# Hybrid decoder trunk on one core: earlier issue of two expert loads, and a first gather split by expert blocks

## The chip, the cores and the metric

The kernel runs on one core of a Trainium2 chip. The metric is the device time of one execution in microseconds, lower is better; the time of a version is the median of its runs. The profile and the trace are of one further execution. PE is the engine for matrix products (TensorE), DVE is VectorE, ACT is ScalarE, POOL is GpSimd; SP issues the transfers (DMA). "L1182" is line 1182 of the kernel before. All data are fp32, so each product of the program stands in the trace as two MATMUL records, each with a weight load (LDWEIGHTS, row "PEld") of its own.

## The reference, cut to what matters

Two layers, each of a mixer, a cross attention and a mixture of experts; 256 tokens of 1024 channels. The part that matters here is the last:

```python
def hier_moe(hn, ...):          # 4 groups of 8 experts, each 1024 -> 256 -> 1024
    g_sel = argmax(t @ w_group + b_group)             # one group for each token
    top_v, top_i = top_k(e_in_group, 2)               # two experts inside it
    for g in range(4):
        hid = silu(t @ w_gate_e[g]) * (t @ w_up_e[g]) # for the 8 experts of the group
        hid = hid * combine[:, g, :, None]
        out = out + einsum('nef,efd->nd', hid, w_down_e[g])
```

`h` becomes `h + CrossAttn(...)` and then `h + hier_moe(norm(h))`.

## The kernel before, in words

**Order of work.** Every engine walks the same hand-written list of stages (`make_order`) for each layer and then runs the expert passes. A stage that fills a PSUM bank is a job; the engine that empties the bank is fixed, and a bank comes back after eight jobs. PE, DVE, ACT and SP are each strictly in program order, and wait for one another by semaphores.

**Before the experts.** The stages at the end of a layer's list are: the query products of the cross attention (`cq`, L897), its scores and values (L1093, L1106), the output product (`co`, L847, four tiles: two token tiles by two halves of the channels), the transposes of the new `h` (`hX`, L821), the router's product (`router`, L1176) with a chain of small operations on DVE behind it (`route`), and the ranks (`rank`, `count`; small products at L1156 to L1167), which number the tokens of each expert. Tokens come in two tiles of 128, called tile 0 and tile 1. For tile 1 the router's product stands in two pieces: the first half of the channels behind `hX`, the second half behind two of the early gather's products.

**The gather.** A pass takes one group: 8 experts with 32 slots each, so 256 slots. `sel` is a 0/1 matrix of tokens by slots; `xg` (gathered tokens, channels in the partitions) is the product of `xn` with `sel`, summed over both token tiles, times the norm's gain. There are 8 channel blocks. The stationary operand is a view of `xn` that takes every eighth channel:

```python
xn_eighth = xn[:, :, :].rearrange("p t (q c) -> p t c q", c=KC)
```

In the first pass of a layer the products of tile 0 are made early, before tile 1 is ranked (stages `early` on PE at L1182, `half` on ACT, which copies the banks to `xg`, scaled). After the rank of tile 1 its eight products follow, and DVE adds the scaled banks to `xg` (L2161). One product moves 256 columns, all slots.

**An expert pass.** It has two blocks (b) of four experts. For a block, PE makes the gate products (i = 0) and the up products (i = 1) at L1228 from the ring `wring`, ACT takes the silu (L1523), DVE the product of the two (L2184), PE transposes it (L1249), ACT copies that (L1527), PE makes the down products (L1267) and scatters them back to tokens (L1284), and DVE adds to `h` (L2193). The first pass also gathers for the second one in its block 1 (`gather_both`, L1182).

**Loads.** SP issues in this order for the first pass: the down rows `xs`, `scr` and `ga` (2048 KB each) once the last values product (`xpv`, L1106) is made; the gate weights of block 0 (4096 KB, ring slots of `cq`); the up weights of block 0 in two halves, one behind each half of `co`; the down rows `qq`; and then the gate weights of block 1 in two halves. The first of these two may be issued only when PE has used half of block 0's gate weights, as they go into the same place. The up weights of block 1 wait in the same way for the up products of block 0, and each pass after that follows.

Of the kernel before, what the change touches and what calls it, by code (L numbers as in the profile page):

```python
# [87 lines left out]
def make_order():  # L88
# [16 lines left out]
    for m in range(len(PAIRS) + 2):  # L105
# [19 lines left out]
        if m >= 6:  # L125
# [151 lines left out]
def trunk(nc, x, mem, w_in, w_ssd_o, w_attn_o, w_out, w_cq, w_ckv, w_co, w_group, w_router,  # L277
          w_gate, w_up, w_down, params, consts, gain_final, out):
    with ExitStack() as ctx:
# [221 lines left out]
        half_s = sem("tile_0_gathered")  # L501
# [9 lines left out]
        half_rdy = sem("tile_0_gathered_x_ready")  # L511
# [21 lines left out]
        out_s = sem("stored")  # L533

# [57 lines left out]
        def _(sp):  # L592
# [77 lines left out]

            def experts(l, u, g, down_ahead=(), opening=False):

                for b in range(NB):
                    for i in range(PARTS):
# [25 lines left out]
                        filled(sp, l, last_job(NCH - W_SLOTS + 2 * i + 1))  # L700
                        settle(sp)
                        sp.wait_ge(gu_s, u * (PARTS * NB) + (PARTS * b + i + 1))
                        settle(sp)
                        src = (w_gate, w_up)[i][l, g, b * BE:(b + 1) * BE].rearrange("j (p k) n -> p j (k n)", p=P)
                        sp.dma_start(up_part[i][:, :, :], src).then_inc(up_part_in[i], 16)
# [5 lines left out]
            for l in range(DEPTH):  # L711
# [22 lines left out]

                filled(sp, l, JOB[(("xpv", 3), 0)])
# [3 lines left out]
                down(l, before, 0, 0, 0)  # L739
# [75 lines left out]
        def _(pe):  # L815
# [91 lines left out]
            def stage(l, st):  # L907
# [226 lines left out]
                elif kind == "early":  # L1134
# [6 lines left out]
                    for c in range(a, b):  # L1141
                        if c == 4:
                            all_drained(pe, l, [JOB[(("co", 1), 1)], JOB[(("hX", 1, 1), 0)]])
                        ins = gather(FIRST_GATHER, c, 0, True, True)
                        if c % 2:
                            ins.then_inc(half_s, 1)
# [37 lines left out]

            def gather_both(cs):

                for c in cs:
                    gather(GATHER, c, 0, True, False)
                    ins = gather(GATHER, c, 1, False, True)
                    if c % 2:  # L1190
                        ins.then_inc(gat_s, 1)

            def expert_pass(u, spared, opened=False, early_rows=False):

                x = xg_ahead if early_rows else xg
# [10 lines left out]
                if opened:  # L1206

                    drained(pe, l, max(k for k in range(NJ) if OWNER[k] == "dve"))
                    drained(pe, l, max(k for k in range(NJ) if OWNER[k] == "act"))
                for b in range(NB):  # L1210
                    for i in range(PARTS):
# [7 lines left out]
                        for k in range(KC):  # L1219
                            if halved and k == KC // 2:  # L1220
                                pe.wait_ge(up_part_in[i], (u * NB + (b + 1)) * 16)
                            if b == 0 and i == 0 and k % 4 == 0:
# [9 lines left out]
                        ins.then_inc(gu_s, 1)  # L1232
                        if opened and b == 1:
# [6 lines left out]
                        if b == 0 and i == 0:  # L1240
                            pe.wait_ge(sel_rdy, u * 2 + 2)
                            for n in range(NB):
# [4 lines left out]
                    pe.wait_ge(hid_s, u * NB + (b + 1))  # L1247
                    for k in range(2):
# [55 lines left out]
        def _(act):  # L1304
# [12 lines left out]
            def stage(l, st):  # L1317
# [174 lines left out]
                elif kind == "half":  # L1492
                    i = st[1]
                    act.wait_ge(half_s, l * len(FIRST_GATHER) + i + 1)
                    for c in (2 * i, 2 * i + 1):
                        ins = nc.scalar.activation(xg[:, c, :], bank[FIRST_GATHER[i]][:, (c % 2) * E * S:(c % 2 + 1) * E * S],
                                                   ACT.Copy, scale=prm_ffn[:, c:c + 1])
                    ins.then_inc(half_rdy, 1)
                elif kind == "router":
# [15 lines left out]

            def expert_pass(u, opened=False, ahead=False):
                for i in () if opened or ahead else (1, 3):
                    gathered(u, xg, i)
                for b in range(NB):
# [3 lines left out]
                    nc.scalar.activation(sil[:, b, :], bank[b][:, 0:F], ACT.Silu).then_inc(sil_s, 1)  # L1523
                    if opened and b == 1:
# [32 lines left out]
        def _(dve):  # L1557
# [588 lines left out]

            def expert_pass(u, g, first_of=None, ahead=False):
                keys = cols(rt, R_KY, TT, G * E)[:, :, bass.ds(g * E, E)]
                within = cols(rt, R_WI, TT, G * E)[:, :, bass.ds(g * E, E)]
                if first_of is not None:  # L2150

                    select(1, keys[:, 1, :]).then_inc(sel_rdy, 1)
                    dve.nop().then_inc(kt_rdy, 1)
                    count_rows(first_of)
                    dve.wait_ge(rt_exp, first_of * TT + 2)
                    slot_weights(1)
                    for i in range(KC // 2):
                        dve.wait_ge(half_rdy, first_of * len(FIRST_GATHER) + i + 1)
                        dve.wait_ge(gat_s, u * 5 + (i + 1))
                        for c in (2 * i, 2 * i + 1):  # L2160
                            ins = V.scalar_tensor_tensor(xg[:, c, :], bank[FIRST_GATHER[i]][:, (c % 2) * E * S:(c % 2 + 1) * E * S],  # L2161
                                                         prm_ffn[:, c:c + 1], xg[:, c, :], ALU.mult, ALU.add)
                        ins.then_inc((xgv_rdy, xga_rdy)[i % 2], 1)
# [13 lines left out]
                for b in range(NB):  # L2177
                    if first_of is not None and b == 1:
# [3 lines left out]
                        gathered(u + 1, xg_ahead, 0)  # L2182
# [106 lines left out]
```

## Time and profile before

| what | before |
|---|---|
| median of 3 runs | 1504.54 us (1503.9 to 1504.69) |
| profiled execution | 1505.97 us, of which its span 1504.2 us |
| PE busy | 1382.0 us (92%) |
| DVE busy | 845.4 us (56%) |
| ACT busy | 385.9 us (26%) |
| DMA on the chain that ended last | 16%, of it `ga` down rows 13% |
| granted PE clock, mean | 0.974 |

Busy shares are means over stages with different limits. The expert passes lie at about 533 to 749 us (layer 0) and 1276 to 1496 us (layer 1). The chain of waits names the work that ended last at each moment; "PEld" rows are weight loads, which run beside the products.

### The profile page before, as it was taken

Reading aid. Unit: us, or ns where it says so; the run is one execution under the profiler, and the core shown is the slowest. Engines: PE = TensorE matmul, PEld = TensorE weight load, DVE = VectorE, ACT = ScalarE, POOL = GpSimd, SP = SyncE. Lnnn points to the kernel's source line nnn. Section 1 sums busy time; section 2 is a strip of 40 time slices with the busy share of each in tenths; the row PEclk is TensorE's granted clock in tenths of the full one; section 3 lists DMA queues with packets and bytes.
Section 4 is the critical chain, followed back from the end, with each engine's and each line's share of the span. In section 5 each row is a group of like instructions: output and inputs, shape, how many; then the busy total and the mean of one; then the engine's idle time right before and its main releaser. Section 6 shows DMA issues by size and latency. Waiting matters only on the chain.

```text
span 1504.2 us, 23997 instructions
## 1 busy us (share of the span) xinstructions
PE 1382.0 (92%) x9670; PEld 1099.4 (73%) x9670; DVE 845.4 (56%) x1613; ACT 385.9 (26%) x875; POOL 70.0 (5%) x65
## 2 busy tenths in 40 slices
PE   8999999999999998767799999999999999978675
PEld 7888888899999564424388888889999996534242
DVE  5477878795875342112265878787958643322022
ACT  2222567421112121001122235675110022111001
POOL 0000420000000000000000014100000000000000
PEclk9999999999999999989999999999999999998997
DMA  9434443353661799999963455433346609999995
GB/s 312 166 119 176 168 157 111 113 196 113 224 228 57 286 398 420 416 415 415 382 220 129 152 182 182 141 113 141 113 174 216 219 13 383 397 403 415 416 418 237
DMA packets 119262, 358.56 MB, mean 238 GB/s; under 512 B 12016, under 2 KB 14448, under 8 KB 103792
## 3 DMA queue, kind: packets, MB, share of 16 engines
q1 hardware_dynamic: 118608, 354.93, 62.1%
q8 instruction: 78, 1.28, 0.4%
q0 software_dynamic: 544, 2.10, 0.4%
q14 instruction: 32, 0.26, 0.1%
HBM read 355.89 MB, written 1.11 MB: 237 GB/s over the span
## 4 chain that ended last, share of the span: by engine, by line
PE 79%; DMA 16%; DVE 3%; issue 1%; SPq 1%; ACT 0%; DVEq 0%; POOL 0%; POOLq 0%; ACTq 0%
PE bank L897 21%; PE bank L900 18%; PE bank L866 13%; DMA ga<-in_w_down_e 13%; PE bank L847 5%; PE bank L1228 4%; PE bank L1182 4%; PE bank L821 3%; DMA wring<-in_w_up_e 2%; PE bank L1284 2%; PE bank L1017 2%; PE bank L1267 1%; PE bank L1106 1%; PE bank L1093 1%; PE bank L1042 1%
## 5 line engine op out<-in xcount | busy, mean ns | idle before, releaser
L866 PE MATMUL bank<-hT,wring 128*128 128x256 f32 x896 | 196.2, 380 | 0.0
L866 PEld LDWEIGHTS bank<-hT,wring 128*128 128x128 f32 x896 | 169.3, 190 | 23.9 <-issue 0.7
L1228 PE MATMUL bank<-wring,big 128*32 128x256 f32 x1536 | 102.8, 427 | 34.8 <-DMA wring<-in_w_up_e 23.7
L1228 PEld LDWEIGHTS bank<-wring,big 128*32 128x32 f32 x1536 | 52.7, 122 | 83.2 <-DMA wring<-in_w_up_e 26.5
L2193 DVE TENSOR_TENSOR h<-bank,h 128x512 f32<-128x512 f32 x64 | 44.2, 691 | 123.0 <-PE bank L1284 123.0
L2184 DVE TENSOR_TENSOR big<-bank,big 128x256 f32<-128x256 f32 x16 | 6.8, 424 | 147.8 <-ACT big L1523 147.8
L1784 DVE SCALAR_TENSOR_TENSOR scr<-bank,prm,scr 128x255 f32<-128x255 f32 (+1 forms) x144 | 62.7, 477 | 46.8 <-ACT scr L1350 44.0
L897 PE MATMUL bank<-hT,wring 128*128 128x128 f32 x736 | 86.9, 276 | 0.8 <-DVE btok L1641 0.8
L897 PEld LDWEIGHTS bank<-hT,wring 128*128 128x128 f32 x736 | 84.2, 192 | 3.4 <-issue 2.1
L1182 PE MATMUL bank<-big,xn 128*128 128x256 f32 x256 | 72.0, 439 | 12.0 <-DVE big L2095 12.0
L1315 ACT ACTIVATE ga<-bank 128x256 f32<-128x256 f32 x48 | 18.4, 383 | 247.8 <-PE bank L897 173.1
L897 PE MATMUL bank<-big,wring 128*128 128x128 f32 x704 | 80.9, 275 | 0.0
L1182 PEld LDWEIGHTS bank<-big,xn 128*128 128x128 f32 x256 | 65.6, 335 | 20.2 <-DVE big L2095 15.4
L897 PEld LDWEIGHTS bank<-big,wring 128*128 128x128 f32 x704 | 79.9, 192 | 0.1
L900 PE MATMUL bank<-wring,hT 128*128 128x256 f32 x336 | 77.1, 379 | 0.0
L900 PE MATMUL bank<-wring,xn 128*128 128x256 f32 x320 | 72.3, 379 | 0.0
L900 PEld LDWEIGHTS bank<-wring,hT 128*128 128x128 f32 x336 | 63.5, 190 | 11.0 <-issue 2.9
L900 PEld LDWEIGHTS bank<-wring,xn 128*128 128x128 f32 x320 | 60.6, 190 | 11.6 <-issue 3.8
L1284 PE MATMUL bank<-big 128*128 128x512 f32 x128 | 63.0, 624 | 0.1
L1611 DVE TENSOR_TENSOR wring<-wring 128x1024 f32<-128x1024 f32 (+1 forms) x44 | 59.5, 1353 | 1.2
L1523 ACT ACTIVATE big<-bank 128x256 f32<-128x256 f32 x16 | 6.1, 383 | 207.0 <-PE bank L1228 207.0
L847 PE MATMUL bank<-wring,qq 128*128 128x512 f32 x128 | 56.9, 595 | 0.0
(368 smaller groups left out, 2322.4 us busy)
## 6 DMA issues: line engine op xcount, KB each, us to landing
wring<-in_w_in SPq DMA_DIRECT2D x68, 1024.0 KB, 7.2
wring<-in_w_gate_e SPq DMA_DIRECT2D x14, 4096.0 KB, 20.3
wring<-in_w_up_e SPq DMA_DIRECT2D x14, 4096.0 KB, 22.4
wring<-in_w_ssd_o SPq DMA_DIRECT2D x16, 1024.0 KB, 6.5
wring<-in_w_ckv SPq DMA_DIRECT2D x16, 1024.0 KB, 7.3
scr<-in_w_down_e SPq DMA_DIRECT2D x8, 2048.0 KB, 26.9
ga<-in_w_down_e SPq DMA_DIRECT2D x8, 2048.0 KB, 29.9
qq<-in_w_down_e SPq DMA_DIRECT2D x8, 2048.0 KB, 25.3
```

The lines of the kernel that those rows point to most:

```text
L821: ins = nc.tensor.transpose(b[:, i * P:(i + 1) * P], src, ident)
L847: ins = nc.tensor.matmul(bank[bank_of(job)][:, 0:width], src[:, k, t * P:(t + 1) * P], wring[:, SLOT[c], k, 0:width], start=i == 0, stop=i ...
L866: ins = nc.tensor.matmul(bank[bank_of(job)][:, i * SEQ:(i + 1) * SEQ], wring[:, SLOT[c], k, m:m + P], src[:, k, :], start=n == 0, stop=n = ...
L897: ins = nc.tensor.matmul(b[:, i * P:(i + 1) * P], w[:, j, i * P:(i + 1) * P], x[:, j, :], start=j == 0, stop=j == k - 1)
L900: ins = nc.tensor.matmul(b[:, 0:HALF_W], x[:, j, :], w[:, j, :], start=j == 0, stop=j == k - 1)
L1017: ins = nc.tensor.matmul(bank[bank_of(job)][:, i * SP_:(i + 1) * SP_], mm_[:, (n + 1) % 2, i * P:(i + 1) * P], xdt[:, n % 2, i * SP_:(i + ...
L1182: return nc.tensor.matmul(bank[banks[c // 2]][:, (c % 2) * E * S:(c % 2 + 1) * E * S], xn_eighth[:, k, c, :], sel[:, k, :], start=start, s ...
L1228: ins = nc.tensor.matmul(bank[b][j * S:(j + 1) * S, i * F:(i + 1) * F], x[:, k, e:e + S], up_part[i][:, j, k * F:(k + 1) * F], start=k == ...
L1284: nc.tensor.matmul(bank[6 + n][:, :], selT[:, b, k * P:(k + 1) * P], yg[:, n * NCOL:(n + 1) * NCOL], start=True, stop=True).then_inc(sct_s, 1)
L1611: V.tensor_tensor(out, a, b, ALU.subtract).then_inc(wsum_rdy, 1)
L1784: ins = V.scalar_tensor_tensor(conv[:, m % 2, i, k:SEQ], b[:, i * SEQ:(i + 1) * SEQ - k], prm[:, w:w + 1], conv[:, m % 2, i, k:SEQ], ALU.m ...
L2193: V.tensor_tensor(hh, bank[6 + n][:, :], hh, ALU.add).then_inc(add_s, 1)
```

## The change

SP issues the first down rows (`xs`) and the first gate weights behind the last query product and ahead of the wait for the values product. The router of tile 1 is finished ahead of the rest of the early gather, and ACT's two exponentials for it get a stage of their own (`exps`). The first pass's gather is made by expert blocks: one product moves the 128 columns of one block, and tile 0 and tile 1 are summed in PSUM; nothing is copied between them (`half` and its semaphores go away). Block 0 of tile 1 is gathered ahead of the gate products, block 1 behind the up products of block 0. DVE scales four of the channel blocks and ACT the other four, for each block of experts.

```diff
-    o += [("part", ("co", 0), 1), ("router", 0), ("open", ("co", 1), 1), ("xn2", 0), ("hX", 1, 0), ("rank", 0)]
-    o += [("part", ("co", 1), 1), ("early", 0, 1), ("hX", 1, 1), ("early", 1, 3), ("half", 0), ("xn2", 1), ("half", 1),
-          ("half", 2), ("router", 1), ("half", 3)]
-    o += [("early", 3, 6), ("rank", 1), ("count",), ("early", 6, 8)]
+    o += [("part", ("co", 0), 1), ("router", 0), ("open", ("co", 1), 1), ("exps", 0), ("xn2", 0), ("hX", 1, 0), ("rank", 0)]
+    o += [("part", ("co", 1), 1), ("early", 0, 2), ("hX", 1, 1), ("router", 1), ("xn2", 1), ("early", 2, 12), ("exps", 1)]
+    o += [("rank", 1), ("count",), ("early", 12, 16)]
...
+                filled(sp, l, last_job(CHUNK[(("cq", 1), 0)]))
+                settle(sp)
+                down(l, before, 0, 0, 0)
+                up(l, before, 0, 0, 0)
                 filled(sp, l, JOB[(("xpv", 3), 0)])
...
-                down(l, before, 0, 0, 0)
...
+            def first_gather(c, b, t):
+                return nc.tensor.matmul(first_gathered(c, b), xn_eighth[:, t, c, :], sel[:, t, b * P:(b + 1) * P],
+                                        start=t == 0 and c % 4 == 0, stop=t == 1 and c % 4 == 3)
...
                     for c in range(KC):
-                        pe.wait_ge(half_rdy, l * len(FIRST_GATHER) + c // 2 + 1)
-                        ins = gather(FIRST_GATHER, c, 1, True, True)
+                        ins = first_gather(c, 0, 1)
...
+                        if opened and b == 0 and i == 1:
+                            for c in range(KC):
+                                ins = first_gather(c, 1, 1)
+                                if c % 2:
+                                    ins.then_inc(gat1_s, 1)
...
+                    if opened and b == 0:
+                        pe.wait_ge(xgv1_rdy, l * 2 + 2)
+                        pe.wait_ge(xga1_rdy, l * 2 + 2)
...
+                if opened:
+                    act.wait_ge(gat_s, u * 5 + 4)
+                    for i in (2, 3):
+                        scale_first(i, 0).then_inc(xga_rdy, 1)
...
+                    if opened and b == 0:
+                        act.wait_ge(gat1_s, l * len(FIRST_GATHER) + 4)
+                        for i in (2, 3):
+                            scale_first(i, 1).then_inc(xga1_rdy, 1)
```

The place in PE's list between the last `co` product and the gate products of block 0 stood before so (L847 `co`, L1182 gather, L821 transposes, L1176 router, L1158 to L1167 rank and count, L1228 gate):

```order
L847 MATMUL bank<-wring,qq 128x512 x4
L1182 MATMUL bank<-big,xn 128x256
L821 MATMUL bank<-cst,h 128x128 x4
L1176 MATMUL bank<-btok,hT 128x36 x4
L1182 MATMUL bank<-big,xn 128x256 x2
L1176 MATMUL bank<-btok,hT 128x36 x4
L1182 MATMUL bank<-big,xn 128x256 x3
L1158 MATMUL bank<-rt,cst 128x32
L1163 MATMUL bank<-rt,cst 128x32
L1167 MATMUL bank<-rt,cst 128x32
L1182 MATMUL bank<-big,xn 128x256 x10
L1228 MATMUL bank<-wring,big 32x256 x32
```

With the change the same place reads (L859 `co`, L1197 gather, L833 transposes, L1186 router, L1168 to L1177 rank and count, L1244 gate):

```order
L859 MATMUL bank<-wring,qq 128x512 x4
L1197 MATMUL bank<-big,xn 128x128 x2
L833 MATMUL bank<-cst,h 128x128 x4
L1186 MATMUL bank<-btok,hT 128x36 x8
L1197 MATMUL bank<-big,xn 128x128 x10
L1168 MATMUL bank<-rt,cst 128x32
L1171 MATMUL bank<-rt,cst 128x32
L1173 MATMUL bank<-rt,cst 128x32
L1177 MATMUL bank<-rt,cst 128x32
L1197 MATMUL bank<-big,xn 128x128 x12
L1244 MATMUL bank<-wring,big 32x256 x32
```

The router's eight products now stand together, and 24 gather products of 128 columns take the place of 16 of 256.

In the first pass PE's list went from the up products of block 0 straight to the transposes; now (L1244 up, L1197 gather, L1275 transposes, L1297 down, L1314 scatter):

```order
L1244 MATMUL bank<-wring,big 32x256 x32
L1197 MATMUL bank<-big,xn 128x128 x8
L1275 MATMUL bank<-cst,big 128x128 x2
L1297 MATMUL bank<-xs,big 32x512 x8
L1297 MATMUL bank<-scr,big 32x512 x8
L1314 MATMUL bank<-big 128x512 x4
L1244 MATMUL bank<-wring,big 32x256 x32
```

The eight products of block 1 and tile 1 stand between the up products and the transposes.

SP's list from the last `co` weights on stood before so:

```order
L616 DMA wring<-in_w_co 128x4x512 x4
L669 DMA xs<-in_w_down_e 128x4x1024
L669 DMA scr<-in_w_down_e 128x4x1024
L669 DMA ga<-in_w_down_e 128x4x1024
L705 DMA wring<-in_w_gate_e 128x4x2048
L684 DMA wring<-in_w_up_e 128x2x2048 x2
L669 DMA qq<-in_w_down_e 128x4x1024
L697 DMA wring<-in_w_gate_e 128x4x1024 x2
L705 DMA wring<-in_w_up_e 128x4x2048
```

and with the change:

```order
L620 DMA wring<-in_w_co 128x4x512 x4
L673 DMA xs<-in_w_down_e 128x4x1024
L682 DMA wring<-in_w_gate_e 128x4x2048
L673 DMA scr<-in_w_down_e 128x4x1024
L673 DMA ga<-in_w_down_e 128x4x1024
L697 DMA wring<-in_w_up_e 128x2x2048 x2
L673 DMA qq<-in_w_down_e 128x4x1024
L710 DMA wring<-in_w_gate_e 128x4x1024 x2
L682 DMA wring<-in_w_up_e 128x4x2048
```

The gate weights of block 0 moved ahead of `scr` and `ga`; from the up halves on the list is the same.

## Rows read from the trace of the kernel before

**Rows 1.** Windows: us; PE, PEld, DVE, ACT, POOL busy; clock, DMA share, GB/s

```profile
484.00:498.00 14.00, 13.75 (x88) 11.21 (x87) 5.32 (x11) 3.22 (x11) 0.00 (x0) 1.00 0.01 2
500.00:502.00 2.00, 2.00 (x6) 0.92 (x5) 0.13 (x1) 0.00 (x0) 0.00 (x0) 1.00 0.95 274
540.00:542.00 2.00, 2.00 (x44) 1.18 (x38) 1.76 (x11) 0.00 (x0) 0.00 (x0) 1.00 0.67 236
542.00:544.00 2.00, 2.00 (x33) 1.09 (x28) 1.49 (x8) 0.00 (x0) 0.00 (x0) 1.00 0.70 236
550.00:740.00 190.00, 144.06 (x1298) 72.93 (x1294) 34.88 (x68) 18.64 (x40) 0.00 (x0) 0.92 1.02 416
```

**Rows 2.** Timeline of SP's issues, layer 0: start us, us, what

```profile
499.02 0.37 SPq L669 DMA_DIRECT2D xs<-in_w_down_e  x1
...
516.97 9.68 SPq L684 DMA_DIRECT2D wring<-in_w_up_e  x2
526.75 0.42 SPq L669 DMA_DIRECT2D qq<-in_w_down_e  x1
540.81 2.10 SPq L697 DMA_DIRECT2D wring<-in_w_gate_e  x2
...
559.66 0.37 SPq L705 DMA_DIRECT2D wring<-in_w_gate_e  x1
...
585.34 0.37 SPq L705 DMA_DIRECT2D wring<-in_w_gate_e  x1
```

**Rows 3.** Chain of waits, 470 to 600 us: start us, us, what

```profile
477.18 5.36 PE bank L897 x48
...
528.52 1.14 PE bank L1182 x4
529.66 0.83 PE bank L1176 x8
...
533.02 0.19 DVE rt L2070
...
533.25 0.41 PE bank L1163 x2
...
533.89 4.96 PE bank L1182 x20
538.84 3.59 PE bank L1228 x64
...
543.02 3.64 PE bank L1228 x64
```

**Rows 4.** Timeline of weight loads near the gather, layer 0

```profile
528.33 0.55 PEld L1182 LDWEIGHTS bank<-big,xn 128*128 128x128 f32 x2
...
533.25 0.30 PEld L1163 LDWEIGHTS bank<-rt,cst 128*128 128x128 f32 x2 [0.92 <-DVE rt L2070]
...
533.69 4.85 PEld L1182 LDWEIGHTS bank<-big,xn 128*128 128x128 f32 x20
```

**Rows 5.** The page's groups of loads: busy us, mean ns of one

```profile
L897 PEld LDWEIGHTS bank<-hT,wring 128*128 128x128 f32 x736 | 84.2, 192 | 3.4 <-issue 2.1
...
L1182 PEld LDWEIGHTS bank<-big,xn 128*128 128x128 f32 x256 | 65.6, 335 | 20.2 <-DVE big L2095 15.4
```

**Rows 6.** Timeline around the first pass, layer 0

```profile
529.22 0.84 ACT L1496 ACTIVATE big<-bank,prm_ffn 128x256 f32<-128x256 f32 x2 [1.09 <-PE bank L1182]
...
546.68 0.38 ACT L1523 ACTIVATE big<-bank 128x256 f32<-128x256 f32 x1 [9.48 <-PE bank L1228]
...
548.49 1.92 PE L1267 MATMUL bank<-xs,big 128*32 128x512 f32 x16 [0.47 <-ACT big L1527]
...
555.88 3.66 PE L1228 MATMUL bank<-wring,big 128*32 128x256 f32 x64
...
565.17 3.66 PE L1228 MATMUL bank<-wring,big 128*32 128x256 f32 x64 [1.49 <-DMA wring<-in_w_up_e]
```

**Rows 7.** Windows, layer 1, second pass's first gate products

```profile
1328.00:1336.00 8.00, 7.17 (x124) 3.96 (x116) 1.93 (x5) 0.38 (x1) 0.00 (x0) 1.00 0.94 357
```

More of the change, by code:

```diff
@@ L698, in experts @@
                             continue
[L700 to L705, printed above, removed]
+                        if not (opening and b == 0):
+                            up(l, u, g, b, i)
                     for i in range(2):
@@ L1141, in stage @@
                     for c in range(a, b):
-                        if c == 4:
+                        if c == KC:
                             all_drained(pe, l, [JOB[(("co", 1), 1)], JOB[(("hX", 1, 1), 0)]])
-                        ins = gather(FIRST_GATHER, c, 0, True, True)
-                        if c % 2:
-                            ins.then_inc(half_s, 1)
+                        first_gather(c % KC, c // KC, 0)
                 elif kind == "rank":
@@ L1206, in expert_pass @@
                 if opened:
-                    drained(pe, l, max(k for k in range(NJ) if OWNER[k] == "dve"))
-                    drained(pe, l, max(k for k in range(NJ) if OWNER[k] == "act"))
+                    all_drained(pe, l, [JOB[(("hX", 1, 1), 0)], JOB[(("hX", 1, 1), 1)], JOB[(("router", 1), 0)]])
                 for b in range(NB):
@@ L1221, in expert_pass @@
                                 pe.wait_ge(up_part_in[i], (u * NB + (b + 1)) * 16)
-                            if b == 0 and i == 0 and k % 4 == 0:
+                            if opened and b == 0 and i == 0 and k % 4 == 0:
+                                pe.wait_ge((xgv_rdy, xga_rdy)[k // 4], u * 2 + 2)
+                            elif b == 0 and i == 0 and k % 4 == 0:
                                 pe.wait_ge(xgv_rdy, u * 2 + (k // 4 + 1))
@@ L1241, in expert_pass @@
                             pe.wait_ge(sel_rdy, u * 2 + 2)
+                            if opened:
+                                drained(pe, l, JOB[(("rank", 1), 0)])
                             for n in range(NB):
@@ L1247, in expert_pass @@
                     pe.wait_ge(hid_s, u * NB + (b + 1))
+                    if opened and b == 0:
+                        drained(pe, l, JOB[(("count",), 0)])
                     for k in range(2):
@@ L1491, in stage @@
                                                    bank[bank_of(job)][:, 0:nh * P].rearrange("p (h t) -> p h t", t=P), ACT.Copy), job)
[L1492 to L1499, printed above, removed]
+                elif kind == "exps":
                     t = st[1]
@@ L1514, in gathered, with scale_first @@
                 ins.then_inc(xga_rdy, 1)
+            def scale_first(i, b):
+                for c in (2 * i, 2 * i + 1):
+                    ins = nc.scalar.activation(xg[:, c, b * P:(b + 1) * P], first_gathered(c, b),
+                                               ACT.Copy, scale=prm_ffn[:, c:c + 1])
+                return ins
             def expert_pass(u, opened=False, ahead=False):
+                if opened:
+                    act.wait_ge(gat_s, u * 5 + 4)
+                    for i in (2, 3):
+                        scale_first(i, 0).then_inc(xga_rdy, 1)
                 for i in () if opened or ahead else (1, 3):
@@ L2145, in gathered, with scale_first @@
                 ins.then_inc(xgv_rdy, 1)
+            def scale_first(i, b):
+                for c in (2 * i, 2 * i + 1):
+                    ins = V.tensor_scalar(xg[:, c, b * P:(b + 1) * P], first_gathered(c, b),
+                                          prm_ffn[:, c:c + 1], None, ALU.mult)
+                return ins
             def expert_pass(u, g, first_of=None, ahead=False):
@@ L2153, in expert_pass @@
                     dve.nop().then_inc(kt_rdy, 1)
+                    dve.wait_ge(gat_s, u * 5 + 2)
+                    for i in (0, 1):
+                        scale_first(i, 0).then_inc(xgv_rdy, 1)
                     count_rows(first_of)
@@ L2156, in expert_pass @@
                     slot_weights(1)
[L2157 to L2163, printed above, removed]
                     V.tensor_scalar(keys, keys, -float(S), None, ALU.add)
@@ L2182, in expert_pass @@
                         gathered(u + 1, xg_ahead, 0)
+                    if first_of is not None and b == 0:
+                        dve.wait_ge(gat1_s, first_of * len(FIRST_GATHER) + 2)
+                        for i in (0, 1):
+                            scale_first(i, 1).then_inc(xgv1_rdy, 1)
                     dve.wait_ge(sil_s, u * NB + (b + 1))
```

15 lines of the change are left out of this document (13 added, 2 removed).

## Prediction, on record before the changed kernel ran

> **What bounds the kernel now.** I read the page's chain of waits first: PE carries most of it, and DMA 16%, almost all of that in the expert passes. So I went to the stage that the change touches with the windows view. From 550 to 740 us the transfers run at 416 GB/s with a DMA share of 1.02 [rows 1], that is without a gap: from there on the layer ends when its bytes have come, whatever PE does. Before the passes it is the other way round: from 484 to 498 us almost nothing is moved, and the stream starts in the window from 500 us, at 274 GB/s [rows 1]. SP's timeline shows why: the first issue is at 499.02 us [rows 2]. 274 of 416 GB/s is 1.3 of 2 us, so bytes flow 1.7 us after an issue. There is one gap in the stream: two windows at 236 GB/s between 540 and 544 us [rows 1], 1.7 us lost. It ends with the issue at 540.81 us [rows 2], the first gate half of block 1, which waits until PE has made half of the gate products that start at 538.84 us [rows 3]. So what sets the end of a layer is: when PE reaches the first gate products, then whether SP's later issues come before the queue is empty. The chain from 528 to 539 us is PE, then DVE's routing, then PE's gather of 20 records in 4.96 us, without a transfer in it [rows 3].
>
> **The earlier loads.** The query products end at 477.18 + 5.36 = 482.5 us [rows 3], so `xs` and the gate weights (6.29 MB, 15.1 us at 416 GB/s) are issued some 16 us earlier and have landed by about 499.5 us. But nothing else moves up with them. `scr` and `ga` (4.19 MB, 10.1 us) flow from 500.7 to 511; the first up half still waits for `co` and is issued at 516.97, and `qq`, behind the second half, at 526.75 us [rows 2]. These last 4.19 MB are in by about 538.5 us, some 3 us sooner than before, and then the queue is empty: all buffers are full, and the next issue is the one that waits for PE's gate products. PE did not wait for any of these bytes before (the only wait of the first pass is 1.49 us at 565.17 us, for the up weights of block 1 [rows 6]). So I cost this edit at nothing; its cover is that PE is later than the bytes, and it turns into a gain only as far as PE reaches the gate products earlier.
>
> **The router of tile 1.** Four gather records (1.14 us) stood between its halves [rows 3] and go behind it. The copies that the second half needs end as the first half does. So the routing chain starts and ends 1.1 us earlier: its flag, which came with 533.02 + 0.19 = 533.2, comes at about 532.1 us [rows 3].
>
> **The gather by blocks.** This is the term that decides. A product of 128 columns needs as many weight loads as one of 256, so tile 0 and tile 1 together go from 32 records to 64. What does one cost? With ordinary weights, 48 records of 128 columns took 5.36 us, 0.112 each [rows 3]. But the gather's weights take every eighth channel. Two ordinary loads took 0.30 us, and as one is recorded with 0.192 they follow at 0.11; two gather loads took 0.55 us, one is recorded with 0.335, and they follow at 0.215; the burst of 20 took 4.85 us, (4.85 - 0.335)/19 = 0.238 each [rows 4, 5]. The pair stood behind a product of 36 columns only, so the 0.215 is the load's own. Halving the columns then saves next to nothing: a record costs between 0.215 and 0.24, and 0.112 is the other end if the load were not what binds. I take 0.23, between the two rows with this very load.
>
> The Trainium skill speaks on both sides. "TensorE: Matmul & The Clock Gate", section "LDWEIGHTS (loading the stationary operand)", gives a load as the number of columns over 1.2, about 107 ns for 128, and names nothing else; the ordinary loads agree at 0.11, the gather's do not. "SBUF — State Buffer", section "Door 1: The DMA port swizzle (why `[64,N]` ≈ `[32,N]`)", says that SBUF has 16-byte lines and that every access that crosses to a new one pays; a step of eight fp32 values does so each time, and 0.215 against 0.11 agrees. By the first page the sum is that of the first rival below, by the second it is mine.
>
> **Sum up to the gate products (layer 0).** The router ends at about 529.2. Ten early products, 20 records, take 4.6 us, until 533.8; the routing is done at 532.1, so DVE now waits for PE. Four small records of 0.11 later the rank of tile 1 starts at 534.25 where it started at 533.25 [rows 3]: +1.0. Behind it stand 8 early records (1.84 us) where there were 4 (0.99, at 4.96/20): +0.85. Tile 1 of block 0 is 16 records either way: 3.68 against 3.97, -0.3. The gate products start about 1.6 us later, at 540.4. The scaling hides: DVE's four blocks lie behind PE's last eight records, and ACT's four lie behind the first half of the gate products (1.8 of 3.59 us [rows 3]); two scaled copies of 256 columns took 0.84 us [rows 6], so one of 128 lies between 0.21 and 0.42, I take 0.31, four are 1.25. Uncovered, those would be 1.25 us more. So the gate half of block 1 is issued 1.6 us later, at 542.4, and bytes flow from 544.1.
>
> **Sum in the first pass.** Up products ended at 543.02 + 3.64 = 546.66 and the down products began at 548.49 [rows 3, 6]. Now the up products end at 548.3, and 16 gather records (3.68 us) follow, until 551.9. ACT starts its four scalings 0.4 later (as after the gather before), needs 1.25, then copies the transposed hidden rows (0.4, like the silu's 0.38 [rows 6]): the down products start at 554.0, 5.5 us later than before. Everything on PE behind them moves along, so the gate products of block 1 move from 555.88 [rows 6] to 561.4, and the issue of the next pass's gate weights from 559.66 [rows 2] to 565.2, with bytes from 566.9. Is the queue empty by then? Gate and up weights of block 1 are 8.39 MB, 20.1 us: before, 540.81 + 1.7 + 20.1 = 562.6, and bytes of the next issue were ready at 561.4, in time by 1.2 us; now 544.1 + 20.1 = 564.2, a new gap of 2.7 us. The stream of the second pass starts at 566.9 instead of 562.6: **+4.3 us a layer**. After that PE is later by about the same (its up products of block 1 waited for data until 565.17 [rows 6] and now start near 569.5), so the issue at 585.34 [rows 2] finds the same backlog, and the rest of the layer, bound by bytes, is shifted as a whole. With 0.215 the same sum gives +3.3, with 0.24 +4.9.
>
> Both layers run the same list: 8.6 us. Layer 1 had one more gap, 357 instead of 416 GB/s over 8 us [rows 7], 1.1 us, which a PE that waits less may or may not repeat; I take half off. The profiled execution had 1505.97 us with a span of 1504.2, 1.4 over the median; the shift is added to the median: 1504.5 + 8.0 = **1512.5 us**.
>
> **Rivals.**
> 1. *The load does not bind at 128 columns* (0.112 a record). Then the early products end before the routing, the rank starts 1.1 earlier, the gather takes 1.8 instead of 3.97 us, and the gate products start at 536.0, 2.8 earlier; the block-1 gather adds 1.8, the down products start 0.8 earlier, and a gap of 0.8 appears ahead of the second pass: -2.0 a layer, 1500.5 us. It decides below about 0.16 a record. For it: the row of L897. Against: the spacing of 0.215 behind a product of 36 columns. 11 in 100.
> 2. *No second gap.* Only the 1.6 us at the gate products count: 1507.7 us. That needs the down products to be late by under 2.9 us instead of 5.5, which 3.7 us of gather ahead of the transposes speak against. 10 in 100.
> 3. *The lead is kept*: the 15 us of bytes moved early come off the end, 1474 us. Against it are the full buffers: the issue at 540.81 follows PE. 3 in 100.
> 4. *A load costs its whole record*, 0.335: the gate products are 6.2 us late, the second pass 10.6 a layer, 1526 us. The burst's 0.238 speaks against it. 4 in 100.
>
> **Chances.** Mine 72 in 100, with its own range 1509 to 1515.5 (0.215 to 0.24 with ACT's copies at 0.42, layer 1's gap kept or not). A measurement of this kernel tells about 0.2%, 3 us, from no change. Faster: rivals 1 and 3, 14. Slower: mine, rival 4 and a little over half of rival 2, 81. The rest, 5, is no difference. The range 1505.5 to 1517 takes in rival 2 and leaves out 1, 3 and 4.
>
> **What would show it.** In the profile after: gather rows of 128 columns at 0.21 to 0.24 us each; the gate products of layer 0 at about 540.4; two gaps in the stream, one from about 538.5 to 544 and one near 565; down products of block 0 near 554; `xs` issued at 482.6. I am wrong if gather records follow at 0.11, if the next pass's gate weights are issued before 562.5, or if the early bytes release something on PE's path that I took for free.

## The result, and the profile after

| what | before | after |
|---|---|---|
| median, side by side on one chip | 1504.69 us (1503.9 to 1505.27, 5 runs) | 1512.93 us (1511.13 to 1513.58, 5 runs) |
| profiled execution | 1505.97 us, span 1504.2 | 1511.51 us, span 1509.7 |
| granted PE clock, mean | 0.974 | 0.976 |

The ratio is 1.005, 95% interval 1.0039 to 1.0061: 8.2 us slower, where 8.0 were forecast. The ratio and its interval are an estimate from all runs of both kernels and not the quotient of the two medians; so are those of the experiments. Ahead of the change the run after is 0.30 us later than the run before; "net" below means that this is taken off.

The chain of waits of after, in layer 0 (start us, us, what):

```profile
528.01 1.71 PE bank L1186 x16
529.72 4.95 PE bank L1197 x20
534.67 0.27 PE bank L1168 x2
534.95 0.35 PE bank L1171 x2
535.30 0.22 PE bank L1173 x2
535.52 0.22 PE bank L1177 x2
535.75 5.79 PE bank L1197 x24
541.54 3.59 PE bank L1244 x64
...
545.71 3.59 PE bank L1244 x64
549.30 4.02 PE bank L1197 x16
553.35 1.14 ACT big L1542 x4
554.49 0.28 ACT big L1565
...
554.81 3.64 PE bank L1297 x32
```

Against [rows 3] and [rows 6]: DVE's routing is gone from the chain, PE now works through from 527 to 553 us. Yet the gate products start at 541.54 where they started at 538.84 (net +2.4), and the down products at 554.81 where they started at 548.49 (net +6.0). The gather (L1197) fills the difference: 60 records here, 14.8 us.

DVE's timeline shows who waits now. The routing's flag (L2108) comes at 532.45, 1.06 net earlier than in [rows 3], and then DVE stands idle for 2.82 us until PE gets to the rank:

```profile
532.27 0.18 DVE L2108 TENSOR_SCALAR rt<-rt 128x32 f32<-128x32 f32 x1
...
535.63 0.19 DVE L2120 TENSOR_TENSOR rt<-bank,rt 128x32 f32<-128x32 f32 x1 [2.82 <-PE bank L1173]
```

The loads of weights on PE's timeline, and the group of them from 520 to 560 us (busy us, mean ns of one), answer to [rows 4] and [rows 5]:

```profile
529.52 4.86 PEld L1197 LDWEIGHTS bank<-big,xn 128*128 128x128 f32 x20
...
535.55 5.79 PEld L1197 LDWEIGHTS bank<-big,xn 128*128 128x128 f32 x24
...
549.23 3.88 PEld L1197 LDWEIGHTS bank<-big,xn 128*128 128x128 f32 x16 [0.41 <-issue]
```

```profile
L1197 PEld LDWEIGHTS bank<-big,xn 128*128 128x128 f32 x64 | 15.6, 334 | 0.8 <-issue 0.7
```

With the prediction's own sum, (5.79 - 0.334)/23 = 0.237 us each: a load, and so a record, costs what it cost with 256 columns.

SP's issues answer to [rows 2]:

```profile
482.98 0.37 SPq L673 DMA_DIRECT2D xs<-in_w_down_e  x1
483.50 0.40 SPq L682 DMA_DIRECT2D wring<-in_w_gate_e  x1
...
517.27 9.67 SPq L697 DMA_DIRECT2D wring<-in_w_up_e  x2
527.03 0.42 SPq L673 DMA_DIRECT2D qq<-in_w_down_e  x1
543.51 2.10 SPq L710 DMA_DIRECT2D wring<-in_w_gate_e  x2
...
565.98 0.37 SPq L682 DMA_DIRECT2D wring<-in_w_gate_e  x1
```

The two loads left 16 and 17 us earlier, the up halves and `qq` where they were, and the two issues that follow PE are late: the gate half by 2.4, the next pass's gate weights by 6.0 us net. The windows (columns as in [rows 1]) show what this does to the stream:

```profile
530.00:532.00 2.00, 2.00 (x10) 2.00 (x10) 1.36 (x9) 0.04 (x1) 0.00 (x0) 0.92 1.02 430
532.00:534.00 2.00, 2.00 (x11) 2.00 (x9) 0.78 (x6) 0.42 (x3) 0.00 (x0) 0.50 0.97 406
534.00:536.00 2.00, 2.00 (x13) 2.00 (x12) 0.22 (x2) 0.00 (x0) 0.00 (x0) 0.73 1.03 416
...
538.00:540.00 2.00, 2.00 (x10) 2.00 (x10) 0.33 (x2) 0.00 (x0) 0.00 (x0) 1.00 0.23 90
540.00:542.00 2.00, 2.00 (x19) 1.71 (x22) 1.71 (x11) 0.43 (x2) 0.00 (x0) 1.00 0.00 0
542.00:544.00 2.00, 2.00 (x44) 1.22 (x40) 1.79 (x10) 1.98 (x4) 0.00 (x0) 1.00 0.04 8
544.00:546.00 2.00, 2.00 (x36) 1.08 (x28) 1.16 (x9) 0.01 (x1) 0.00 (x0) 1.00 0.55 121
...
564.00:566.00 2.00, 2.00 (x37) 1.07 (x29) 0.00 (x0) 0.00 (x0) 0.00 (x0) 1.00 0.75 311
566.00:568.00 2.00, 2.00 (x9) 2.00 (x10) 0.00 (x0) 0.00 (x0) 0.00 (x0) 1.00 0.54 106
...
1328.00:1336.00 8.00, 7.99 (x83) 3.17 (x72) 3.53 (x6) 1.19 (x2) 0.00 (x0) 1.00 1.01 415
```

The four windows from 538 to 546 us add up to 219 GB/s, where four full ones would add up to 4 x 416 = 1664: 8 x (1 - 219/1664) = 6.95 us are lost, for 1.7 before. That is 5.2 more, and as the bytes ahead of the gap had come 3.0 us sooner (net, the table below), the stream behind it is 2.2 us late. From 564 to 568 us another 4 - 2 x 417/416 = 2.0 us are lost, where nothing was lost before (426 GB/s in each of the two windows). That is the second gap.

To compare streams as a whole I added up the bytes of all DMA packets of each trace by the time of their end, and took the time at which as many bytes had moved. The columns are us later than in the profiled run of before; 80 MB is ahead of the change, 95 MB shortly before the gate products, 100 MB between the gaps, 150 MB in the middle of layer 0's passes, 240 MB ahead of layer 1's change, 285 MB behind its two gaps, 350 MB near the end. The last column is the median less that of before on the same chip.

```
version               80     95    100    150    240    285    350 MB   median
after                0.4   -2.6    2.6    4.6    3.5    7.4    5.9       +8.2
loads_only          -0.2   -3.0   -0.3   -0.3    0.0   -0.3   -1.3       -0.7
gather_only          0.5    0.4    3.3    7.0    7.1   10.9    9.5       +8.3
after_packed        -0.5   -3.3   -3.4   -3.0   -4.2   -6.2   -7.7       -6.2
after_packed_again  -0.1   -3.0   -2.9   -2.4   -0.8   -3.3   -4.8       -4.8
before_packed       -0.3   -0.5   -0.9   -0.9   -0.5   -1.1   -1.9       -1.8
gather_only_packed  -0.6   -0.7   -2.3   -2.3   -2.5   -4.3   -5.7       -6.2
no_blocks_packed     0.0   -2.9   -1.5   -0.2   -0.4   -1.9   -3.3       -2.4
router_only         -0.5   -0.6   -1.3   -1.3   -1.0   -1.9   -3.2       -4.4
block1_cut          -0.2   -3.2    1.6    2.1    2.3    5.6    4.1       +3.9
packed_reordered     0.0   -2.9   -2.9   -2.5   -3.8   -6.5   -8.0       -6.1
```

The row of after shows the whole of layer 0: ahead by the early loads, 2.6 behind after the first gap, 4.6 after the second (4.2 net of the 0.4 at 80 MB), then constant, as the stream is without gaps. From 285 to 350 MB every version gains 0.8 to 1.5 us: that is the run of before losing time there [rows 7], of which `loads_only` and `before_packed`, with 1.0 and 0.8, lose a part too.

### The profile page after: what moved, and what is told of

It is laid out like the page before. It is cut to its first block, busy times and chain, and to the rows that moved or that the text cites. A ratio compares the mean times of both kernels' runs of the same rounds, so it can differ in the third digit from the quotient of the medians.

```text
span 1509.7 us, 24122 instructions
## 1 busy us (share of the span) xinstructions
PE 1392.9 (92%) x9734; PEld 1112.3 (74%) x9734; DVE 843.2 (56%) x1613; ACT 384.0 (25%) x875; POOL 70.1 (5%) x65
## 3 DMA queue, kind: packets, MB, share of 16 engines
q8 instruction: 78, 1.28, 0.3%
## 4 chain that ended last, share of the span: by engine, by line
PE 83%; DMA 13%; DVE 2%; issue 1%; ACT 1%; SPq 0%; DVEq 0%; POOL 0%; ACTq 0%; POOLq 0%
PE bank L909 21%; PE bank L912 18%; PE bank L878 13%; DMA ga<-in_w_down_e 11%; PE bank L1244 5%; PE bank L859 5%; PE bank L1192 4%; PE bank L833 3%; PE bank L1314 3%; PE bank L1197 2%; PE bank L1029 2%; PE bank L1297 2%; DMA wring<-in_w_up_e 1%; PE bank L1118 1%; PE bank L1105 1%
## 5 line engine op out<-in xcount | busy, mean ns | idle before, releaser
L1244 PE MATMUL bank<-wring,big 128*32 128x256 f32 x1536 | 102.1, 425 | 34.2 <-DMA wring<-in_w_up_e 18.8
L1244 PEld LDWEIGHTS bank<-wring,big 128*32 128x32 f32 x1536 | 51.9, 122 | 82.2 <-DMA wring<-in_w_up_e 21.0
L1192 PE MATMUL bank<-big,xn 128*128 128x256 f32 x192 | 54.1, 444 | 12.0 <-DVE big L2133 12.0
L1192 PEld LDWEIGHTS bank<-big,xn 128*128 128x128 f32 x192 | 49.3, 335 | 19.4 <-DVE big L2133 15.3
L1314 PE MATMUL bank<-big 128*128 128x512 f32 x128 | 62.9, 623 | 0.1
L859 PE MATMUL bank<-wring,qq 128*128 128x512 f32 x128 | 56.9, 595 | 0.0
```

The lines of the kernel that those rows point to most:

```text
L859: ins = nc.tensor.matmul(bank[bank_of(job)][:, 0:width], src[:, k, t * P:(t + 1) * P], wring[:, SLOT[c], k, 0:width], start=i == 0, stop=i ...
L1192: return nc.tensor.matmul(bank[banks[c // 2]][:, (c % 2) * E * S:(c % 2 + 1) * E * S], xn_eighth[:, k, c, :], sel[:, k, :], start=start, s ...
L1244: ins = nc.tensor.matmul(bank[b][j * S:(j + 1) * S, i * F:(i + 1) * F], x[:, k, e:e + S], up_part[i][:, j, k * F:(k + 1) * F], start=k == ...
L1314: nc.tensor.matmul(bank[6 + n][:, :], selT[:, b, k * P:(k + 1) * P], yg[:, n * NCOL:(n + 1) * NCOL], start=True, stop=True).then_inc(sct_s, 1)
```

## The experiments

### The two halves of the change apart

`loads_only` is the kernel before with the two early issues and nothing else; `gather_only` is the changed kernel with the two loads at their old place. The edit of `loads_only`, cut to its main lines:

```diff
+                filled(sp, l, last_job(CHUNK[(("cq", 1), 0)]))
+                settle(sp)
+                down(l, before, 0, 0, 0)
+                up(l, before, 0, 0, 0)
                 filled(sp, l, JOB[(("xpv", 3), 0)])
...
-                down(l, before, 0, 0, 0)
```

Expected of `loads_only`:

> The kernel before with nothing but the two earlier issues (down rows xs and the gate weights of block 0). Theory 1, that the 8 us come from twice as many gather records at 0.24 us each: the lead in bytes is given back when the queue runs empty ahead of PE's first gate products, so no difference from before, 1504 to 1505.5 us, and the first gate half of block 1 is issued at the same time as before (about 541 us). Theory 2, that the earlier loads disturb something (queue order, later issues): slower, 1508 us or more, with that issue later. Theory 3, that the lead in bytes is kept to the end: faster by tens of us.

Expected of `gather_only`:

> The changed kernel with the loads issued where they were before. Theory 1: as slow as the change, 1511 to 1514 us, gate products of layer 0 near 541 us, two gaps in the stream of bytes, each about as long as in the change. Theory 2: most of the loss goes away, 1506 us or less.

`loads_only`: 1504.41 us (12 runs) beside 1505.09 of before, ratio 0.9991 (0.9983 to 1.0). 3.0 us ahead at 95 MB, 0.3 at 100: the lead ends at the gate half, which still waits for PE. `gather_only`: 1513.38 us (6 runs), ratio 1.0055 (1.0042 to 1.0069). So the slowdown is all in the rest of the change, the gather and the router (the router alone is no loss, `router_only` below), and the loads are worth nothing as long as PE is late; that `gather_only` is 0.5 us over after lies inside the intervals. Its profiled run, 1.7 us over its own median, has a larger second gap (two windows at 66 and 20 GB/s), and its clock stood at half for longer (columns as above):

```profile
532.00:534.00 2.00, 2.00 (x10) 2.00 (x10) 0.80 (x6) 0.42 (x3) 0.00 (x0) 0.51 1.02 426
534.00:536.00 2.00, 2.00 (x12) 2.00 (x10) 0.02 (x1) 0.00 (x0) 0.00 (x0) 0.50 1.01 414
536.00:538.00 2.00, 2.00 (x10) 2.00 (x10) 0.60 (x2) 0.00 (x0) 0.00 (x0) 0.50 0.98 395
...
566.00:568.00 2.00, 2.00 (x44) 1.10 (x36) 0.36 (x2) 0.00 (x0) 0.00 (x0) 1.00 0.16 66
568.00:570.00 2.00, 2.00 (x15) 1.80 (x8) 0.00 (x0) 0.00 (x0) 0.00 (x0) 1.00 0.15 20
```

The larger gap comes mainly from the down products of block 0, which ran at half clock there too (0.50 from 556 to 558 us) and took 5.34 us where after has 3.64; the chain of `gather_only`:

```profile
555.52 5.34 PE bank L1293 x32
```

### Is it the step of eight in the weights?

The same two lines were changed in both kernels: ACT writes `xn` so that the channels of one block lie side by side, and the gather's weights are read without a step. Nothing else differs.

```diff
-        xn_eighth = xn[:, :, :].rearrange("p t (q c) -> p t c q", c=KC)
+        xn_eighth = xn[:, :, :].rearrange("p t (c q) -> p t c q", c=KC)
...
-                    nc.scalar.activation(xn[:, t, :], h[:, t, :], ACT.Copy,
+                    nc.scalar.activation(xn_eighth[:, t, :, :], h[:, t, :].rearrange("p (q c) -> p c q", c=KC), ACT.Copy,
```

Expected of the changed kernel so:

> The changed kernel, but ACT writes the normed tokens of the experts' stage with the channels of each block side by side, so that the gather's weights are read without a step; the same numbers are computed. Theory 1: gather records of 128 columns follow at 0.11 us instead of 0.24, the gate products of layer 0 start about 2.8 us before those of the kernel before instead of 2.4 behind, down products of block 0 0.8 us before, and the time is about 1500.5 us, 12 below the change. Theory 4, that the loss is in the waits for the scalings of ACT and DVE and not in the loads: 1510 us or more. What ACT pays for reading with a step is open, between nothing and another 1.1 us for each of two tiles, neither ahead of the gate products.

Expected of the kernel before so:

> The kernel before with the same packed writing of the normed tokens. Theory 1: a record of 256 columns takes 0.216 us for its columns alone (as the other products of this size), so 20 records save 0.5 us a layer ahead of the gate products: 1503.5 us, not told from before by much.

`after_packed`: 1498.94 us (8 runs) beside 1505.09, ratio 0.9966 (0.9952 to 0.9979). `before_packed`: 1503.26 us (12 runs), ratio 0.9989 (0.998 to 0.9998). The groups of `after_packed` from 515 to 560 us (busy us, mean ns):

```profile
L1197 PE MATMUL bank<-big,xn 128*128 128x128 f32 x64 | 8.1, 280 | 0.0
L1197 PEld LDWEIGHTS bank<-big,xn 128*128 128x128 f32 x64 | 7.6, 192 | 0.9 <-issue 0.9
L1359 ACT ACTIVATE xn<-h,sums 128x1024 f32<-128x1024 f32 x2 | 4.3, 2150 | 0.5 <-POOL sums L777 0.5
```

and its chain of waits:

```profile
532.32 1.94 PE bank L1197 x16
534.28 1.12 DVE big L2188 x4
...
535.57 3.64 PE bank L1244 x64
```

64 records take 8.1 us where they took 16.1 in after, 16 of them 1.94 where 4.02: 0.121 each. The chain of `before_packed` has the other half of the proof, its records of 256 columns:

```profile
533.30 4.44 PE bank L1182 x20
537.74 3.59 PE bank L1228 x64
```

That is 0.222 each, for 0.248 in [rows 3]. So with packed weights a record's time goes with its columns (0.222 to 0.121), with stepped weights it does not (0.248 to 0.247): what binds there is the load, and halving the columns doubles the load's bill. The whole sign of the change hangs on two lines that the change does not touch: with the step it costs 8.2 us; without, it gains 4.3, from 1503.26 (`before_packed`) to 1498.94 (`after_packed`), which ran beside the same kernel before.

The price is on ACT: its copy of 1024 channels reads with the step now, 2150 ns where after has 1141. It is hidden: the copy of tile 1 starts at 528.09 us and ends at 530.24, and the products that read it start behind the rank, at 532.32.

The Trainium skill, "SBUF — State Buffer", section "Door 1: The DMA port swizzle (why `[64,N]` ≈ `[32,N]`)", says that each access which crosses to a new 16-byte line pays a penalty. Both measurements agree: 0.237 us a load with the step and 0.119 (7.6/64) without, and ACT's 2150 against 1141 ns. The Trainium skill, "TensorE: Matmul & The Clock Gate", section "LDWEIGHTS (loading the stationary operand)", gives the number of columns over 1.2, an estimate of 107 ns for 128. The packed load is near that with 0.119 us; the stepped one, with 0.237, is not.

### What the second gap is worth

`block1_cut` is the changed kernel with 4 of the 16 records of block 1 and tile 1 left; it leaves out the other 12, so tokens of tile 1 lack three quarters of their channels in block 1 of the first pass.

```diff
-                            for c in range(KC):
-                                ins = first_gather(c, 1, 1)
-                                if c % 2:
-                                    ins.then_inc(gat1_s, 1)
+                            for c in (3, 7):
+                                first_gather(c, 1, 1).then_inc(gat1_s, 2)
```

> The changed kernel with 6 of the 8 products of tile 1 for block 1 left out (12 of 16 records), so that the tokens of tile 1 are missing in three quarters of block 1's channels in the first pass; the gate products start as in the change. It tells the second gap from the first. Prediction's step: the down products of block 0 come 2.9 us earlier than in the change, the next pass's gate weights are issued before the queue is empty, and only the first gap's 2.4 us a layer are left: 1508.7 us. Rival 2 of the prediction, that there is no second gap: as the change, 1512.9 us.

1509.69 us (7 runs) beside 1505.76, ratio 1.0028 (1.0016 to 1.004). SP's timeline:

```profile
542.58 2.09 SPq L710 DMA_DIRECT2D wring<-in_w_gate_e  x2
...
562.67 0.37 SPq L682 DMA_DIRECT2D wring<-in_w_gate_e  x1
```

The next pass's gate weights leave 3.3 us earlier than in after (565.98); 0.6 of that this run is ahead already at the transposes of `h` (526.79 against 527.35), so 2.7 are from the edit. In the table the step between 100 and 150 MB falls from 2.0 to 0.5 us. What is left, 1.6 at 100 MB, is the first gap. So in layer 0, and by the medians (3.9 of 8.2 us), each gap carries about half of the loss, and the rival without a second gap fails on the trace, not only on the total. Layer 1 of this run does not show it: its step from 240 to 285 MB is 3.3 us, for 3.9 in after. Its down products of block 0 took 5.34 us there (from 1297.41 us, at a granted clock of 0.55 and 0.60 in the windows), where after's took 3.64, and without these 1.7 us about 1.6 would be left.

### Which part of the gain is the early loads', which the blocks', which the router's

Four more versions: the packed change with the loads at their old place (`gather_only_packed`); the packed change without the split, that is 256 columns and copies between the tiles (`no_blocks_packed`), with the packed change again beside it; and the kernel before with the router in one piece (`router_only`), of which this is the edit:

```diff
...
-    o += [("part", ("co", 1), 1), ("early", 0, 1), ("hX", 1, 1), ("early", 1, 3), ("half", 0), ("xn2", 1), ("half", 1),
-          ("half", 2), ("router", 1), ("half", 3)]
+    o += [("part", ("co", 1), 1), ("early", 0, 1), ("hX", 1, 1), ("router", 1), ("early", 1, 3), ("half", 0), ("xn2", 1), ("half", 1),
+          ("half", 2), ("exps", 1), ("half", 3)]
...
```

> The packed version of the change with the loads issued where they were before, to see what the earlier loads are worth once PE reaches the gate products earlier. Theory 1, that the lead turns into a gain only as far as the queue would otherwise still be full: the first gate half of block 1 is issued near 537.6 us, while the queue still holds bytes until about 541.4, so the gap of 1.7 us goes but no more: about 1.3 us a layer slower than the packed version, 1501.5 us. Rival, that the earlier loads are worth nothing there either: 1499 us.

> The change without its block split: early loads, the router of tile 1 in one piece ahead of the early gather, packed xn, and the old gather of 256 columns with copies between the tiles. Theory 1 (once xn is packed, splitting the gather by blocks is worth little, since a record of 256 columns takes 0.22 us and two of 128 take 0.24): rank of tile 1 at about 1.1 us earlier than before, gate products of block 0 at 537.5 to 538.0, gate half of block 1 issued at 539.5 to 540, no second gap in the stream, 1500 to 1501.5 us. Rival (the split itself pays, as it takes ACT's copies out and lets only block 0 stand ahead of the gate products): the gate products later than 538.2, and 1502.5 us or more, with after_packed at 1499.

> The changed kernel with packed xn a second time, beside the version without the split on the same chip: 1498 to 1500 us, gate products of block 0 at 535.6, gate half issued at 537.6.

> The kernel before with the two halves of tile 1's router product made one behind the other, and ACT's exponentials in a place of their own; gather and loads as before. By the prediction's step the routing ends 1.1 us earlier and the gate products start 1.0 to 1.1 us earlier, as the early products that are left (10 records, 2.4 us) end before it: 2 us over both layers, 1502.7 us. Rival, that the products behind the router make PE late for the rank: 1504.5 us.

`gather_only_packed`: 1499.51 us (5 runs) beside 1505.76, ratio 0.9959 (0.9945 to 0.9972). I expected 1501.5 and missed; by the median the lead is worth nothing here either. The traces say why it can't be much: the loads put the stream 3 us ahead at 95 MB, but at the old place the queue still holds bytes when the gate half is issued (537.50 us), so that version has no gap at all there and is 2.3 ahead at 100 MB by PE alone, against 3.4 and 2.9 with the early loads: about 1 us.

`no_blocks_packed`: 1502.16 us (11 runs) beside 1504.53, ratio 0.998 (0.9971 to 0.9989); `after_packed_again`: 1499.72 us (5 runs), ratio 0.9965 (0.9952 to 0.9979). The gate products came at 537.30 and the gate half was issued at 539.33, as expected for a split worth little, but the median is above the 1501.5 I allowed and below the rival's 1502.5. The two intervals overlap; the two sets of runs compared with each other, on one chip, have means 2.3 us apart (95% interval 0.4 to 4.2), so that the split pays something is likely, but not how much. The traces give it 1.4 us in layer 0 (2.9 against 1.5 ahead at 100 MB) and 1.0 in layer 1 (2.5 against 1.5 from 240 to 285 MB). That sum equals the 2.4 between the medians, but the two profiled streams are only 1.5 apart at 350 MB. Beside that, PE waited 2.29 us for the up weights of block 1 in this run of `no_blocks_packed` and came back at half clock, so 64 records took 5.35 us for 3.66:

```profile
562.00:564.00 2.00, 0.00 (x0) 0.00 (x0) 0.00 (x0) 0.60 (x2) 0.00 (x0) 1.00 1.02 426
564.00:566.00 2.00, 1.99 (x28) 1.10 (x32) 0.00 (x0) 0.00 (x0) 0.00 (x0) 0.76 1.01 422
566.00:568.00 2.00, 2.00 (x24) 1.06 (x20) 0.00 (x0) 0.00 (x0) 0.00 (x0) 0.50 1.03 430
```

The stream then falls from 1.5 us ahead at 100 MB to 0.2 at 150.

`router_only`: 1501.33 us (7 runs), ratio 0.9972 (0.9961 to 0.9983), where I expected about 2 us less. Its chain of waits:

```profile
528.77 2.57 PE bank L1182 x10
...
532.18 4.96 PE bank L1182 x20
537.14 3.59 PE bank L1228 x64
```

The gate products are 1.1 to 1.2 us net earlier, as worked out. The stream gains 0.8 net in layer 0, 0.9 from 240 to 285 MB, and 1.3 behind that, where before's run lost them by itself. So the change of the router is worth some 1.7 us by the traces; why the median is 4.4 lower stays open. Nor do the medians add up: `no_blocks_packed`, which has this router, the early loads and the packed weights, is 2.4 lower, less than the router alone; beside the same runs of before, `gather_only_packed` (1499.51) is only 1.8 under `router_only`. So how the gain of the packed change is shared among its parts stays open; what is shown is that with the step it is a loss.

### A last try at the second gap

With packed weights, block 1's gather was put behind the transposes of the hidden rows, and DVE's and ACT's work for these ahead of the scalings.

> The packed version with block 1's gather of tile 1 behind the transposes of block 0's hidden rows instead of ahead of them, and DVE's product and ACT's copy of those rows ahead of the scalings. Theory 1: the down products of block 0 come about 1.3 us earlier than in the packed version, which takes away its second gap of 0.4 us a layer: 1498 us. If the time is set by bytes alone from the first gate half on, it can't gain more than that gap.

1499.68 us (5 runs) beside 1505.76, ratio 0.9961 (0.9947 to 0.9974): as `after_packed`. The next pass's gate weights left at 558.16 us, 558.11 in `after_packed`. As this run is 0.48 later at the gate products (536.03 against 535.55), its down products (546.99 against 546.94) and that issue come 0.43 earlier, not 1.3: the moved gather now ends just ahead of the down products, which start behind it. The step between 100 and 150 MB stays at 0.4, where the 0.43 could have closed it; why it does not is open. All the versions with packed weights and the split are at 1499 to 1500 us, 0.3 to 0.4% under before, and none can be told from another.

## Why the prediction was right, point by point

**What bounds.** Right. PE's arrival at the gate products and at the next pass sets the two issues, and in layer 0 the stream moves with them wherever the queue had run empty.

**The early loads at nothing.** Right, by `loads_only`. The empty queue was forecast from 538.5 us; the window from 538 has 90 GB/s, 0.4 us of stream, so it emptied at 538.4.

**The router, 1.1 us.** Right: 1.06 at the flag. As said, DVE then waits for PE, 2.82 us, so nothing of it arrives.

**The gather record.** The mechanism was right, shown by the two packed versions. Only the size was a little low: the loads follow at 0.237, the upper of the two rows that I stood between, and on the chain 20 take 4.95 us (0.247, as 256 columns did in [rows 3]), not 4.6.

**The gate products.** Forecast +1.6, measured +2.4. The early products began 0.2 later (the router's end follows from [rows 3] as 528.52 + 0.83 = 529.35, not 529.2) and took 0.35 more; four small records took 0.62 for 0.45, at half clock; the 24 records behind them took 5.79 for 5.52. That is 1.0, less 0.2, as the rank's last products took 0.44 where before had 0.63.

**The first pass.** Forecast 554.0 for the down products, measured 554.5 net. The up products end 0.7 later than forecast and the 16 records take 0.34 more; ACT starts with the last record where I had 0.4 between, and takes 1.14 for 1.25.

**The second gap and the sum of a layer.** Forecast 2.7 and +4.3, measured 2.0 and +4.2 net. The next issue came 0.5 later than forecast (565.68 net for 565.2), and the gap began later still, since the stream started 1.0 us later at the gate half than forecast; the sum, which hangs on the second gap's end, was met.

**Layer 1.** The term was right, +3.9 (3.5 at 240 MB to 7.4 at 285) where 4.3 were forecast. Of the allowance for the gap of [rows 7] I had taken half, 0.6; after has 415 GB/s in that window and wins back 1.5 us up to 350 MB. Between the layers it wins 1.1 more (4.6 to 3.5): the clock from 748 to 760 us was 0.86 in before and 1.00 in after, and the 16 transposes there took 3.44 us in before and 1.94 in after. So the profiled pair differs by 5.5 us: 0.4 + 4.2 + 3.9 - 1.1 - 1.5 = 5.9 at 350 MB, and 0.4 behind that. The medians differ by 8.2, close to 4.2 + 3.9 alone. Before's profiled run is 1.3 over its median and after's 1.4 under its own, which makes up the 2.7; that before's two losses are of that one run fits this, but the other executions have no trace to show it. That the total was met to 0.2 us is therefore partly luck. Layer 1's 3.9 for 4.3 fell into the 0.6 that I had taken off for something else, and the packed change, run twice, came out 6.2 and 4.8 us under before.

**The rivals.** The first (0.112 a record) is the case of the packed weights, and `after_packed` went as it said: the gate products at 536.1 (535.57, with the 0.50 added that this run is ahead at the transposes) for the 536.0 given, 1498.94 for 1500.5 us. With the step it does not occur. The second gap is there, the lead is lost at the gate half, and no record costs 0.335.

## What to carry to other kernels

Before splitting a product into narrower ones, compare the spacing of its records with that of ordinary ones: if the weights are read with a step, the load is the bill, and each piece pays it whole; lay the operand out packed first. Bytes moved early are worth only what the next issue that waits for the engine lets through, so look up the first issue behind them that they do not move. Experiments that each undo one thing found the two lines that turned the sign, which the change alone could not show.

## What the runs showed of the hardware that was not expected

- **The granted clock fell in a busy stretch.** After has 0.50, the 1.2 GHz level, in the window from 532 us, and `gather_only` from 532 to beyond 538, with PE working without a pause before it fell, from 529.7 and 529.8 us on with stepped records of 128 columns. `block1_cut` has the same stretch with 1.00 throughout, and so has after in layer 1, so it is not bound to happen; the versions without that stretch have 1.00 too.
- **A record bound by its load hardly sees the clock.** `gather_only` took 5.87 us for 24 records at half clock, after 5.79 for as many at full. The small rank products (two records) rose from 0.22 us in `router_only` to 0.35 in after and 0.43 in `gather_only`.
- **After a wait PE comes back at half clock** in some executions (`no_blocks_packed`: idle to 564.0 us, then 0.76 and 0.50 in the windows), and this alone made a product group 1.7 us longer. Before has the same in layer 1, 0.53 from 1309 to 1312 us. The length of the wait alone does not decide it: ahead of the down products PE was idle for 1.28 us in after and went on at full clock, and for 1.29 us in `gather_only` and went on at half; ahead of the transposes at the start of layer 1 it was idle for 2.48 us in both, and before went on at half, after at full. Such drops differ between executions and put a us or two into a single profile that no edit explains.
